# Where 23 top-k rounds of the attention stand in VectorE's program

**Profile.** One profiled execution on the slowest core, in us unless ns is written; L12 is line 12 of the kernel. 1 busy time (PEld: TensorE's weight loads), 2 busy tenths in 40 slices (PEclk: granted clock), 3 DMA queues, 4 the chain that ended last, 5 costly groups with the idle time before them and its releaser, 6 DMA issues.

```text
span 1204.5 us, 25969 instructions
## 1 busy us (share of the span) xinstructions
PE 1152.4 (96%) x10637; PEld 1088.7 (90%) x10637; DVE 482.8 (40%) x842; ACT 305.7 (25%) x585; POOL 585.1 (49%) x767
## 2 busy tenths in 40 slices
PE   5999989999999999999999999999999999999995
PEld 3987979889888889878889999999999999999994
DVE  5245597873444446776245334222100012220113
ACT  4233334433133343333340122211000011110102
POOL 3442456661022226633236665565656565565651
PEclk8999999999799999999999999999999999999998
DMA  6334433130100032122232222222222222222222
GB/s 217 85 81 78 75 75 100 53 95 4 36 4 3 7 127 86 55 69 80 79 123 75 75 79 71 70 78 71 78 75 74 76 73 78 70 78 71 79 70 88
DMA packets 47176, 89.23 MB, mean 74 GB/s; under 512 B 6600, under 2 KB 9040, under 8 KB 46896
## 3 DMA queue, kind: packets, MB, share of 16 engines
q1 hardware_dynamic: 42656, 76.70, 20.6%
q10 hardware_dynamic: 4432, 11.22, 4.3%
HBM read 80.06 MB, written 7.83 MB: 73 GB/s over the span
## 4 chain that ended last, share of the span: by engine, by line
PE 84%; DVE 10%; issue 3%; POOL 1%; ACT 1%; DMA 1%; SPq 0%; DVEq 0%; POOLq 0%; ACTq 0%
PE acc L628 36%; PE acc L629 24%; PE wk L761 3%; PE acc L827 2%; PE acc L825 2%; PE acc L813 2%; PE wk L628 1%; DVE invs L1863 1%; PE wk L629 1%; PE wk L1111 1%; PE acc L655 1%; PE acc L1084 1%; PE wk L1095 1%; PE wk L789 1%; DVE score L1747 1%
## 5 line engine op out<-in xcount | busy, mean ns | idle before, releaser
L555 POOL TENSOR_TENSOR w_lo<-w_raw,w_hi 128x512 fp32r<-128x512 f32 x242 | 323.8, 1338 | 20.2
L552 POOL TENSOR_TENSOR w_hi<-w_raw,ones_w 128x32 fp32r<-128x32 f32 x242 | 69.7, 288 | 431.8 <-PE acc L629 396.8
L628 PE MATMUL acc<-h_hi,w_hi 128*128 128x384 f32 x568 | 200.0, 352 | 10.0 <-DVE kxs L1765 7.9
L628 PE MATMUL acc<-h_lo,w_hi 128*128 128x384 f32 x568 | 192.7, 339 | 0.0
L628 PE MATMUL acc<-h_hi,w_lo 128*128 128x384 f32 x568 | 192.6, 339 | 0.0
L629 PE MATMUL acc<-h_lo,w_hi 128*128 128x256 f32 x568 | 159.2, 280 | 0.0
L629 PE MATMUL acc<-h_hi,w_hi 128*128 128x256 f32 x568 | 159.1, 280 | 0.0
L629 PE MATMUL acc<-h_hi,w_lo 128*128 128x256 f32 x568 | 159.1, 280 | 0.0
L553 POOL TENSOR_SCALAR w_hi<-w_raw 128x480 fp32r<-128x480 f32 x242 | 152.1, 628 | 0.0
L628 PEld LDWEIGHTS acc<-h_hi,w_hi 128*128 128x128 f32 x568 | 107.3, 189 | 17.9 <-DVE kxs L1765 8.7
L629 PEld LDWEIGHTS acc<-h_hi,w_hi 128*128 128x128 f32 x568 | 107.4, 189 | 0.4
(11 more groups left out here) (388 smaller groups left out, 2276.9 us busy)
## 6 DMA issues: line engine op xcount, KB each, us to landing
w_raw<-w SPq DMA_DIRECT2D x242, 256.0 KB, 2.6
line_scratch<-line ACTq DMA_DIRECT2D x8, 384.0 KB
xT<-xT SPq DMA_DIRECT2D x4, 640.0 KB, 6.0
x<-xT ACTq DMA_DIRECT2D x1, 2560.0 KB, 8.9
y<-x ACTq DMA_DIRECT2D x8, 320.0 KB, 2.6
bias_p<-line_scratch SPq DMA_DIRECT2D x8, 256.0 KB, 4.6
kc<-k_cache SPq DMA_DIRECT2D x8, 256.0 KB, 2.5
vc<-v_cache SPq DMA_DIRECT2D x8, 256.0 KB, 2.6
```

Of the source, the lines that this page charges most:

```text
L552: nc.gpsimd.tensor_tensor(hi[:, s, 0:LEAD], w_raw[:, r, 0:LEAD], ones_w[:], ALU.mult).then_inc(w_high, 1)
L555: nc.gpsimd.tensor_tensor(lo[:, s, :], w_raw[:, r, :], hi[:, s, :].bitcast(F32), ALU.subtract).then_inc(w_split, 1)
L628: mm(out[:, 0:CUT], w_, x_[:, k0 + b, 0:CUT], start=go, stop=end)
```

**Starting point.**

| what | value |
|---|---|
| time, median of 3 runs | 1202.67 us (1196.81 to 1204.58) |
| profiled execution | 1206.26 us, its span 1204.5 us |
| PE busy | 1152.4 us (96%) |
| VectorE (DVE) busy | 482.8 us (40%) |
| ScalarE (ACT) busy | 305.7 us (25%) |
| POOL busy | 585.1 us (49%) |
| chain of waits, by engine | PE 84%, DVE 10%, issue 3%, POOL 1%, ACT 1% |
| DVE busy, 340 to 420 us (middle tiles) | 9.40, 9.80, 9.93, 9.40 us in each 20 us |
| DVE busy, 440 to 560 us (steps with rounds) | 14.50, 13.45, 14.14, 16.84, 14.18, 16.59 us in each 20 us |
| PE busy, 440 to 560 us | 18.29, 20.00, 20.00, 18.62, 18.45, 20.00 us in each 20 us |

**Reference program.**

```python
def trunk_layer(x, ...):
    proj = rms_norm(x, p['norm1_g']) @ p['w_in']
    q, k, v, qi, ki, wi, p_rw, ga, gb = split_cols(proj, IN_SPLITS)
    att = dsa_attention(q, qi, wi, k_all, v_all, ki_all, ...)
    rw, wkv_T = rwkv7_mix(p_rw, shift0, wkv0, p)
    mixed = sigmoid(ga) * (att @ p['w_att_out']) + sigmoid(gb) * (rw @ p['w_rw_out'])
    x = x + mixed @ p['w_out']
    return x + square(relu(rms_norm(x, p['norm2_g']) @ p['w_ff1'])) @ p['w_ff2'], ...

def dsa_attention(...):                      # per block of 128 queries
    s = einsum('bqhd,bsd->bqhs', qi_b, k_idx)
    score = einsum('bqh,bqhs->bqs', wi_b, relu(s))
    _, idx = lax.top_k(score, topk)          # 128 of up to 512 keys, 132 of 528 for the samples
    ...                                      # softmax over the chosen keys only, times v

def rwkv7_mix(...):
    def step(S, inp):
        sa = einsum('bhij,bhj->bhi', S, kk_t)
        S = S * d_t - sa * b_t + v_t * k_t
        return S, einsum('bhij,bhj->bhi', S, r_t)
    S_T, ys = lax.scan(step, wkv0, ...)
```

**Patch.** The attention's steps keep 18 of their 41 rounds (two in each of steps 0 to 5, three in steps 6 and 7). Each of the three middle tiles gets seven, between the additions of its inverse, and the last recurrence gets two. The order of the rounds among themselves stays: next in line are 8 rounds over 384 columns, then 17 over 528, then 16 over 512.

```diff
-TOPK_IN_STEP = [3] * 7 + [4] + [4] * 4 + [0] * 4
+TOPK_IN_STEP = [2] * 6 + [3] * 2 + [0] * 8
...
+            def more_rounds():
+                nonlocal done_rounds
+                topk_rounds(done_rounds, 1)
+                done_rounds += 1
...
                 dve_inverse(following, 0, 1)
                 dve_y_centre(i)
                 dve_inverse(following, 1, 0)
+                more_rounds()
                 dve_inverse(following, 1, 1)
+                more_rounds()
                 dve_inverse(following, 2, 0)
+                more_rounds()
                 dve_inverse(following, 2, 1)
                 dve_y_var(i)
                 dve_inverse(following, 3, 0)
+                more_rounds()
                 dve_inverse(following, 3, 1)
+                more_rounds()
                 dve_y_root(i)
                 dve_inverse(following, 4, 0)
+                more_rounds()
                 dve_inverse(following, 4, 1)
+                more_rounds()
 
             i = NT - 1
             dve_state(i, 0)
+            more_rounds()
             dve_state(i, 1)
             dve_y_centre(i)
+            more_rounds()
```

**Forecast.** It took the middle tiles as bound by the inverse's loop through VectorE, PE and ScalarE, and the attention by PE. Tiles 9 + last recurrence 1 - attention 3 = 7 us slower: 1209 us, range 1201 to 1216 us.

**After the run.** The edit cost 0.61% of the run time.

The changed kernel takes 1208.26 us (median of 9 runs, 1205.53 to 1214.65); the kernel before took 1200.76 us beside it (9 runs, 1196.81 to 1211.27). The ratio is 1.0061, with a 95% interval of 1.0037 to 1.0084: 7.3 us slower, between 4.4 and 10.1.

What follows compares the result with a forecast made beforehand.

Steps and rivals of the forecast that it cites:

- The term of step 8: In the attention: step 8 took 14.0 us against step 9's 13.2, so its four rounds stood in the way by 0.8 us.

**Why the prediction came out.**

The forecast was 1209 us from 1202.67, 7 us slower (which makes 1209.7); measured were 7.3 us, from 4.4 to 10.1. The main cause is where nine of the 23 rounds stand: between the two additions of levels 2, 3 and 4 of the inverse, three in each middle tile; the six of levels 2 and 3 carry most of it, 6.7 of the 8.1 us that the three tiles grew. With only these nine moved ahead of level 0's first addition of the same tile, the three tiles took 30.97, 30.96 and 35.41 us, within 0.01 us of before the change, instead of 32.93, 34.38 and 38.10, and the ratio to the kernel before went from 1.0061 to 0.9997.

- *A round between two additions lengthens the loop by 1.15 us, 9 us in three tiles, those of level 4 partly covered.* Right in the mechanism, and near in size: 8.1 us. The forecast priced all nine over 528 columns, but the first tile's are over 384. At levels 2 and 3 a round over 384 columns cost 0.9 us and one over 528 columns 1.2 us; at level 4 other products of TensorE covered all but 0.5 us. The second addition of level 2 started 1.86 us behind the first, not 0.93, and TensorE's waits for the additions grew from 2.5 to 9.1 us. VectorE runs in program order, so the addition waits for the round; TensorE takes both parts ahead of both updates, so the first half's update waits for the second half's addition as well, although its own operand lay ready 1.25 us earlier (346.03 and 347.28 us). The Trainium skill, page "TensorE: Matmul & The Clock Gate", has both orders: "ACT/DVE are strict FIFO" (section "Architectural detail: the array is 16× 32×32, not 1× 128×128") and matmuls that stay in program order, with only the weight loads pulled ahead (section "Step-by-step: what each phase is for"). The trace agrees: the addition stood behind the round, and the update behind the part, by the times just given.
- *Rounds behind a second addition mostly fit into its wait.* Right, and better than that: with the nine others moved, the four that stayed in each tile cost nothing.
- *The round behind the last centring delays POOL's last normalization by 1 us, the other round of the last recurrence is free.* Right: from the last recurrence's first state product to POOL's last normalization it took 14.43 us, not 13.34, and 13.34 again with that one round in attention step 5. The two state products stood 5.30 us apart before and after.
- *The attention gives back 3 us, of which 0.8 in step 8, since step 9's 13.2 us are TensorE's own pace.* The sum is near, but its parts were wrong. The term of step 8 was mis-sized: it fell by 2.86 us, from 14.02 to 11.16, as TensorE had waited 2.65 us in it for the sample's attention weights, which VectorE normalized behind the rounds. Step 9 was no measure for it: step 8 is the first with a sample sequence, so TensorE has no sample of the step before to weigh in it (1.06 + 0.48 us in step 9 of the changed kernel), and it turns and weighs the query block before, with one key tile less (0.4 us less); its own pace is 11.2 us. Steps 9 to 11 fell by 0.8 us together. In all, 3.65 us came back in these four steps and none in steps 0 to 7, so the 2.2 us that the forecast looked for outside step 8 weren't there but for these 0.8.
- *Not in the forecast:* a stretch of six microseconds at TensorE's lower clock level in attention step 1, which cost 2.75 us in the profiled execution of the changed kernel and hid most of those 3.65. TensorE had waited 2.81 us for split weights ahead of it, against 1.71 before, where no fall followed. With the wait at 2.81 us and the nine rounds moved to the front of their tiles, the stretch was half as long and cost 1.5 us; with the round behind the last centring moved to step 5 as well, and the wait at 1.71 us, there was none; with that one round moved alone, there was one of some 3.5 us behind the same 1.71 us. So what decides it stays open. The Trainium skill, page "TensorE: Matmul & The Clock Gate" (section "What's actually happening"), ties the level to how busy the array has been recently. That these falls came behind a wait agrees with it; which wait brings one, no run here shows.

That errors of both signs met in the sum is luck in part: the 2.75 us weren't foreseen, the tiles cost 0.9 us less than forecast, and steps 8 to 11 gave 0.65 us more.

**What to carry to other kernels.**

Filler work for an idle engine has a place, not only an amount: put it where that engine waits longest for one thing, here 5.8 us ahead of a tile's first addition, and not between two results that an in-order consumer takes one behind the other, where 0.25 us was all the slack. An engine that is idle half of a loop can still be on its critical path at every iteration. And the gain to be had at the old place is read from the busy engine's wait for the work to be moved (here 2.65 us in one step), not from the length of a neighbouring step, which may have other work.

**What was not expected of the hardware.**

TensorE's clock fell to its lower level in stretches that differ between executions of nearly the same program. In the sample tile, ahead of anything the change touches, it stood at 0.50 in 300 to 310 us in the kernel before and at 1.00 in the changed one, which was worth 6.5 us, almost as much as the whole effect. In attention step 1 TensorE's wait of 1.71 us was followed by a fall in one of three profiled executions, and the wait of 2.81 us in both that had it. Where an effect of a few microseconds is looked for, two profiles must be aligned behind such a stretch before their spans are compared.
